# Attention probabilities normalised inside the transposing product: a diagonal of reciprocal sums made by ScalarE in place of VectorE's multiplication

## The chip, the cores and the metric

The kernel runs on one core of a Trainium2 chip. The metric is the device time of one execution in microseconds (us). The engines are named as in the profile: PE is TensorE's matmul part and PEld its weight load, DVE is VectorE, ACT is ScalarE, POOL is GpSimd, SP is the queue that issues DMAs. Each engine works through its own instructions in order and waits on semaphores that others raise.

## The reference, cut to what matters

One encoder layer on 1024 tokens of width 2048: a combined input projection, three head groups (a gated delta rule in two directions, windowed attention with a sink, cross-attention into 256 memory tokens), a gate, an output projection. The change lies in the two attention groups:

```
def windowed_gqa_with_sink(q, k, v, sink):          # 8 query heads, window of 128 on both sides
    s = jnp.einsum('bnqhgd,bnkhd->bnhgqk', qb, kw).astype(F32) * (d ** -0.5)
    s = jnp.where(mask, s, -jnp.inf)
    m = jnp.maximum(jnp.max(s, axis=-1, keepdims=True), sink_l)
    p = jnp.exp(s - m)
    p = p / (jnp.sum(p, axis=-1, keepdims=True) + jnp.exp(sink_l - m))
    o = jnp.einsum('bnhgqk,bnkhd->bnqhgd', p.astype(v.dtype), vw)

def memory_cross_attention(q, k, v):                # 4 heads, 256 memory tokens
    s = jnp.einsum('bshd,bmhd->bhsm', q, k).astype(F32) * (d ** -0.5)
    p = jax.nn.softmax(s, axis=-1)
    return jnp.einsum('bhsm,bmhd->bshd', p.astype(v.dtype), v)
```

## The kernel before, in words

Four stages run one after the other: `front_stage` (projections), `delta_stage` (the delta rule), `attention_stage` (L1407) and `output_stage`. Only `attention_stage` is touched. Everything in it is fp32.

It walks over 8 blocks `h` of 128 queries, and in each block over five units `u`. Units 0 to 3 are windowed attention, two heads each, with 128x384 scores per head. Unit 4 (`LAST`) is the cross-attention: four heads with 128x256 scores. The loop over blocks is written out, so no loop instruction stands between units. Buffers `sm`, `prob`, `ps`, `rsum`, `negm` are doubled by the parity of the unit (`odd`).

The order of the work is written by hand, one list per engine:

- TensorE, per unit (L1745): `scores` of unit u+2 (L1699, or L1704 for the cross-attention unit), `transposes` of unit u (L1718, or L1723): each 128x128 piece of `prob` is turned over into PSUM `tp` by `pe.transpose` with the identity, three pieces per window head, and for the cross-attention unit two rounds of four pieces. Then, once a block, `window_values` of the block before (L1732, after unit 0), `rotate` of the next block's queries (L1684, after unit 1), `memory_values` of the block before (L1741, after unit 2).
- VectorE, per unit (L1640): `maxima` of unit u+1 (L1593 to L1601, or L1603 to L1608), then `probabilities` of unit u: add the sink's exponential to the sum (L1615), reciprocal (L1617 or L1624), multiply `prob` by it, one instruction per head (L1621, two of 128x384; L1628, four of 128x256). After unit 1 come `results` of the block before (L1637) and `queries` of the next block (L1577 to L1584, which wait in the middle for `rotate`), after unit 3 the second `results`.
- ScalarE, per unit (L1551): `exps` of unit u+1 (L1525 and L1527, or L1532), with the sums taken along by `accum_out`, then `take_t` of unit u: two copies of `tp` into `pt_b` (L1545) or `pt_c` (L1548).

Two waits set the pace of a unit: `transposes` waits for `b_p`, which the multiplications raise (for the cross-attention unit all four of them, before its first piece), and `take_t` waits for `b_t`, which the last piece of each half raises. `pe.transpose(out, in, identity)` and `pe.matmul(out, a, b)` both load their second argument as weights and stream the third.

Of the kernel before, what the change touches and what calls it, by code (L numbers as in the profile page):

```python
# [19 lines left out]
ALU = mybir.AluOpType  # L20
ACT = mybir.ActivationFunctionType
# [4 lines left out]
P = 128  # L26
D_MODEL, SEQ, MEM_LEN = 2048, 1024, 256
# [1379 lines left out]
def attention_stage(nc, c, proj, early, mixed, stored):  # L1407
# [6 lines left out]
    BLK, W = SEQ // P, 3 * P  # L1414
    U = 5
    LAST = U - 1
    with ExitStack() as stack:
        n = Names(nc, stack, "at_")
# [8 lines left out]
        q_rope, q_tmp, q_mem = n.sb("q_rope", [P, 2, 4, P]), n.sb("q_tmp", [P, 4, P]), n.sb("q_mem", [P, 2, 4, P])  # L1427
        sm = n.sb("sm", [P, 2, 2, W])
        prob = n.sb("prob", [P, 2, SEQ])
        mx, negm, rsum, diff, sinks = (n.sb(x, [P, 2, 4]) for x in ("mx", "negm", "rsum", "diff", "sinks"))  # L1430
        pt_b, pt_c = n.sb("pt_b", [P, 2, 3, 2, 4, P]), n.sb("pt_c", [P, 2, C_HEADS, P])
        out_b, out_c = n.sb("out_b", [P, 4, P]), n.sb("out_c", [P, 4, P])
        ps = n.ps("ps", [P, 2, 2, HALF])
        tp, po, px = n.ps("tp", [P, 2, HALF]), n.ps("po", [P, HALF]), n.ps("px", [P, HALF])
# [5 lines left out]
        b_s, b_a, b_m, b_n, b_e, b_es, b_d, b_p = (  # L1440
            n.sem(x) for x in ("b_s", "b_a", "b_m", "b_n", "b_e", "b_es", "b_d", "b_p"))
# [8 lines left out]
        def blocks(slot):  # L1450

            for h in range(BLK):
                slot(h, h % 2, h < BLK - 1, 0 if h == 0 else 2 if h == BLK - 1 else 1)

        def after(h, k):

            return h >= k
# [50 lines left out]
        @block.scalar  # L1508
        def _(act):

            for m in range(2):
                act.wait_ge(k_mt, m + 1)
                act.activation(mem_v[:, m], ps[:, 1, m], ACT.Copy).then_inc(k_mk, 1)
            for half in range(2):
                act.wait_ge(k_v, half + 1)
                act.activation(v_rows[:, 1 + 4 * half:5 + 4 * half], tp[:, half].rearrange("p (a n) -> p a n", n=P),
                               ACT.Copy).then_inc(k_vd, 1)

            def exps(h, u, odd, parity):
                if u < LAST:  # L1520
                    act.wait_ge(b_n, h * 9 + (2 * u + 2))
                    if not (h == 0 and u < 2):
                        act.wait_ge(b_t, h * 10 + (2 * u - 2))
                    for i in range(2):
                        act.activation(prob[:, odd, i * W:i * W + W], sm[:, odd, i], ACT.Exp,  # L1525
                                       bias=negm[:, odd, i:i + 1], accum_out=rsum[:, odd, i:i + 1]).then_inc(b_e, 1)
                    act.activation(sinks[:, odd, 0:2], diff[:, odd, 0:2], ACT.Exp).then_inc(b_es, 1)  # L1527
                else:
                    act.wait_ge(b_n, h * 9 + 9)
                    act.wait_ge(b_t, h * 10 + 6)  # L1530
                    for i in range(4):
                        act.activation(prob[:, odd, i * MEM_LEN:(i + 1) * MEM_LEN],  # L1532
                                       ps[:, odd, i // 2, bass.ts(i % 2, MEM_LEN)], ACT.Exp,
                                       bias=negm[:, odd, i:i + 1], scale=rq[:, bass.ds(h, 1), 8 + i],
                                       accum_out=rsum[:, odd, i:i + 1]).then_inc(b_e, 1)

            def take_t(h, u):
                if u == 0 and after(h, 2):
                    act.wait_ge(b_o, h * 2 - 3)
                if u == LAST and after(h, 1):  # L1540
                    act.wait_ge(b_o, h * 2)
                for i in range(2):
                    act.wait_ge(b_t, h * 10 + (2 * u + i + 1))
                    if u < LAST:
                        act.activation(pt_b[:, h % 2, :, i, u], tp[:, i, 0:W].rearrange("p (a n) -> p a n", n=P),  # L1545
                                       ACT.Copy).then_inc(b_td, 1)
                    else:
                        act.activation(pt_c[:, i], tp[:, i].rearrange("p (a n) -> p a n", n=P),  # L1548
                                       ACT.Copy).then_inc(b_td, 1)

            def slot(h, parity, more, w):  # L1551
                for u in range(U):
                    if u < LAST:
                        exps(h, u + 1, (parity + u + 1) % 2, parity)
                    elif more:
                        exps(h + 1, 0, (parity + U) % 2, 1 - parity)
                    take_t(h, u)

            exps(0, 0, 0, 0)
            blocks(slot)  # L1560

        @block.vector
        def _(dve):
# [47 lines left out]
            def probabilities(h, u, odd):  # L1611
                if u < LAST:
                    dve.wait_ge(b_e, h * 12 + (2 * u + 2))
                    dve.wait_ge(b_es, h * 4 + (u + 1))
                    dve.tensor_tensor(rsum[:, odd, 0:2], rsum[:, odd, 0:2], sinks[:, odd, 0:2], ALU.add).then_inc(b_d, 1)  # L1615
                    dve.wait_ge(b_d, h * 9 + (2 * u + 1))
                    dve.reciprocal(rsum[:, odd, 0:2], rsum[:, odd, 0:2]).then_inc(b_d, 1)  # L1617
                    dve.wait_ge(b_d, h * 9 + (2 * u + 2))
                    for i in range(2):
                        part = prob[:, odd, i * W:i * W + W]  # L1620
                        dve.tensor_scalar(part, part, rsum[:, odd, i:i + 1], None, ALU.mult).then_inc(b_p, 1)  # L1621
                else:
                    dve.wait_ge(b_e, h * 12 + 12)
                    dve.reciprocal(rsum[:, odd], rsum[:, odd]).then_inc(b_d, 1)  # L1624
                    dve.wait_ge(b_d, h * 9 + 9)
                    for i in range(4):
                        part = prob[:, odd, i * MEM_LEN:(i + 1) * MEM_LEN]
                        dve.tensor_scalar(part, part, rsum[:, odd, i:i + 1], None, ALU.mult).then_inc(b_p, 1)  # L1628

            def results(h, parity, which):  # L1630

# [8 lines left out]
            def slot(h, parity, more, w):  # L1640
                for u in range(U):
                    if u < LAST:
                        maxima(h, u + 1, (parity + u + 1) % 2, w)
                    elif more:
                        maxima(h + 1, 0, (parity + U) % 2, NEXT_WINDOW(h))
                    probabilities(h, u, (parity + u) % 2)
                    if h > 0 and u == 1:
                        results(h - 1, 1 - parity, 0)
                    if more and u == 1:
                        queries(h + 1, 1 - parity)  # L1650
                    if h > 0 and u == 3:
                        results(h - 1, 1 - parity, 1)
# [11 lines left out]
        def _(pe):  # L1664
# [43 lines left out]
            def transposes(h, u, odd):  # L1708
                for i in range(2):
                    if u < LAST:  # L1710
                        pe.wait_ge(b_p, h * 12 + (2 * u + i + 1))
                    else:
                        pe.wait_ge(b_p, h * 12 + 12)
                    if not (h == 0 and u == 0):
                        pe.wait_ge(b_td, h * 10 + (2 * u + i - 1))
                    if u < LAST:
                        for kc in range(3):
                            last = pe.transpose(tp[:, i, bass.ts(kc, P)], prob[:, odd, i * W + kc * P:i * W + (kc + 1) * P],  # L1718
                                                c["ident"][:])
                    else:  # L1720
                        for head in range(C_HEADS):
                            at = head * MEM_LEN + i * P
                            last = pe.transpose(tp[:, i, bass.ts(head, P)], prob[:, odd, at:at + P], c["ident"][:])  # L1723
                    last.then_inc(b_t, 1)

            def window_values(h):
# [211 lines left out]
def program(nc, args, out):  # L1938
# [5 lines left out]
    with ExitStack() as stack:  # L1944
# [21 lines left out]
        for name in shapes:  # L1966
# [6 lines left out]
            ("cw", [P, 1]), ("sink", [P, 2, 4]), ("rot", [P, P]), ("half_ones", [P, 2]), ("pair_ones", [P, P]))}  # L1973
        delta_stage(nc, c, proj, gate_rows, cols, args, mixed, stored, kv_scratch, early)
        attention_stage(nc, c, proj, early, mixed, stored)
        held.close()
        output_stage(nc, c, mixed, args["w_out"], args["x"], out)
# [97 lines left out]
```

## Time and profile before

| what | us |
|---|---|
| three runs | 2289.95, 2303.8, 3636.28 |
| their median | 2303.8 |
| the profiled execution | 2288.83 |
| its span | 2286.8 |
| attention stage in it | about 1747 to 1912 |

The span is the time from the first to the last instruction of the program on the core; the profiled execution's own time is 2.0 us more. Times in rows are counted from the start of the span. A row of a timeline has the start, the length of a run of equal instructions, the engine, the line, the operation, output and inputs, shapes and the count, and in brackets the idle time of the engine just before it and what ended it. A row of groups has the count, the busy time in us, the mean length of one in ns, then the idle time before them. Rows of equal instructions that overlap count as one stretch.

### The profile page before, as it was taken

The numbers are of one execution on the slowest core, as the hardware profiler recorded it, in microseconds if no ns is written. First come the engines' busy times: TensorE is split into PE (matmuls) and PEld (weight loads), VectorE is DVE, ScalarE is ACT, GpSimd is POOL, SyncE is SP. The second block draws the span as 40 slices with busy tenths as digits, with TensorE's granted clock in tenths as the row PEclk, the third lists the DMA queues.
The fourth block names the chain that finished last, engine by engine and source line by source line (L and its number), as shares of the span: only waits on it lengthen the run. The fifth ranks groups of instructions, "written<-read, shape, count | busy, mean of one in ns | idle before, by whom it ended". The sixth has DMA issues, their size and how long they took to land. (4 is left out here: it accounts for less than half of the span.)

```text
span 2286.8 us, 28447 instructions
## 1 busy us (share of the span) xinstructions
PE 2148.4 (94%) x11264; PEld 1790.1 (78%) x11264; DVE 1058.0 (46%) x1834; ACT 667.9 (29%) x1019; POOL 336.6 (15%) x208
## 2 busy tenths in 40 slices
PE   6999999999999999999994999999997886999998
PEld 6788888888888888888873888888885554888887
DVE  7764354353353311221315666666655885322222
ACT  6511111111111101111205455555544665211111
POOL 4300000000000000000003455555521000000000
PEclk9999999999999999999997999999999997999999
DMA  6521221221212221222203131111111226434432
GB/s 226 191 92 65 73 83 55 83 81 57 83 67 70 83 83 55 83 70 68 66 28 122 47 124 66 65 65 66 47 66 55 67 76 226 176 136 165 140 128 92
DMA packets 78866, 210.87 MB, mean 92 GB/s; under 512 B 7328, under 2 KB 33056, under 8 KB 74560
## 3 DMA queue, kind: packets, MB, share of 16 engines
q1 hardware_dynamic: 69232, 174.57, 23.0%
q0 software_dynamic: 9552, 35.19, 3.9%
q8 instruction: 53, 0.87, 0.2%
q14 instruction: 29, 0.24, 0.0%
HBM read 165.11 MB, written 44.63 MB: 92 GB/s over the span
## 5 line engine op out<-in xcount | busy, mean ns | idle before, releaser
L73 PE MATMUL pr_acc<-x_hi,pr_w_lo 128*128 128x512 f32 (+1 forms) x1760 | 675.9, 384 | 26.2 <-DVE pr_w_lo L432 23.4
L74 PE MATMUL pr_acc<-x_lo,pr_w_hi 128*128 128x512 f32 (+1 forms) x1760 | 674.4, 383 | 0.0
L75 PE MATMUL pr_acc<-x_hi,pr_w_hi 128*128 128x512 f32 (+1 forms) x1760 | 674.4, 383 | 0.0
L73 PEld LDWEIGHTS pr_acc<-x_hi,pr_w_lo 128*128 128x128 f32 x1760 | 334.4, 190 | 91.7 <-issue 24.3
L74 PEld LDWEIGHTS pr_acc<-x_lo,pr_w_hi 128*128 128x128 f32 x1760 | 334.4, 190 | 63.6 <-issue 0.2
L75 PEld LDWEIGHTS pr_acc<-x_hi,pr_w_hi 128*128 128x128 f32 x1760 | 334.3, 190 | 63.6
L348 ACT ACTIVATE pr_w_hi<-pr_w_raw 128x1024 fp32r<-128x1024 f32 x118 | 124.8, 1059 | 749.3 <-PE pr_acc L75 729.4
L533 DVE TENSOR_TENSOR pr_padded<-pr_acc,pr_rstd 128x512 f32<-128x512 f32 x82 | 56.5, 692 | 518.5 <-PE pr_acc L75 518.4
L73 PE MATMUL ou_acc<-ou_w_hi,ou_m_lo 128*128 128x512 f32 x512 | 200.5, 392 | 18.7 <-DVE ou_w_lo L1870 18.7
L74 PE MATMUL ou_acc<-ou_w_lo,ou_m_hi 128*128 128x512 f32 x512 | 200.2, 391 | 0.0
L75 PE MATMUL ou_acc<-ou_w_hi,ou_m_hi 128*128 128x512 f32 x512 | 200.2, 391 | 0.0
L256 POOL DMA_DIRECT2D proj_scratch<-pr_res x49 | 26.1, 533 | 1010.1 <-DVE pr_res L556 829.4
L1870 DVE TENSOR_TENSOR ou_w_lo<-ou_w_raw,ou_w_hi 128x2048 fp32r<-128x2048 f32 x32 | 73.3, 2292 | 199.7 <-ACT ou_w_hi L1837 199.7
L432 DVE TENSOR_TENSOR pr_w_lo<-pr_w_raw,pr_w_hi 128x1024 fp32r<-128x1024 f32 x118 | 148.0, 1290 | 0.2 <-ACT pr_w_hi L348 0.2
L1837 ACT ACTIVATE ou_w_hi<-ou_w_raw 128x2048 fp32r<-128x2048 f32 x32 | 61.3, 1916 | 261.9 <-PE ou_acc L75 259.0
L73 PEld LDWEIGHTS ou_acc<-ou_w_hi,ou_m_lo 128*128 128x128 f32 x512 | 96.8, 189 | 38.9 <-ACT ou_m_hi L1842 18.8
L545 DVE SCALAR_TENSOR_TENSOR pr_conv<-pr_padded,pr_head_taps,pr_conv 128x1024 f32<-128x1024 f32 x96 | 123.3, 1285 | 3.4
L74 PEld LDWEIGHTS ou_acc<-ou_w_lo,ou_m_hi 128*128 128x128 f32 x512 | 96.8, 189 | 20.3
L75 PEld LDWEIGHTS ou_acc<-ou_w_hi,ou_m_hi 128*128 128x128 f32 x512 | 96.8, 189 | 20.2
L1240 PE MATMUL dl_ring<-dl_wt,dl_mt 128*128 128x128 f32 x768 | 104.4, 285 | 8.4 <-DVE dl_wt L1063 8.4
L1240 PEld LDWEIGHTS dl_ring<-dl_wt,dl_mt 128*128 128x128 f32 x768 | 94.2, 194 | 20.1 <-DVE dl_wt L1063 12.0
L1069 DVE TENSOR_TENSOR dl_dt<-dl_ring,dl_dt 128x256 f32<-128x256 f32 x192 | 78.7, 411 | 44.7 <-PE dl_ring L1246 42.2
(245 smaller groups left out, 2507.9 us busy)
## 6 DMA issues: line engine op xcount, KB each, us to landing
pr_w_raw<-in_w_in SPq DMA_DIRECT2D x118, 512.0 KB, 5.2
ou_w_raw<-in_w_out SPq DMA_DIRECT2D x32, 1024.0 KB, 5.0
proj_scratch<-pr_res POOLq DMA_DIRECT2D x49, 512.0 KB, 5.2
dl_qk<-proj_scratch SPq DMA_DIRECT2D x8, 1024.0 KB, 4.9
dl_grow<-gate_rows SPq DMA_DIRECT2D x8, 1024.0 KB, 7.5
ou_x_in<-in_x SPq DMA_DIRECT2D x8, 1024.0 KB, 7.3
out<-ou_res POOLq DMA_DIRECT2D x8, 1024.0 KB, 4.7
pr_res<-in_x_t SPq DMA_DIRECT2D x11, 512.0 KB, 6.0
```

Of the source, the lines that this page charges most:

```text
L73: pe.matmul(out, w_lo, x_hi, start=first, stop=False)
L74: pe.matmul(out, w_hi, x_lo, start=False, stop=False)
L75: return pe.matmul(out, w_hi, x_hi, start=False, stop=last)
L256: pool.dma_start(proj[bass.ds(first + j, 1)].rearrange("a p n -> p (a n)"), gate_raw if kind == "g" else res[:, j % 2]).then_inc(s_st, 16)
L348: return act.activation(w_hi[:, b], w_raw[:, b], ACT.Copy).then_inc(s_hi, 1)
L432: dve.tensor_tensor(w_lo[:, b], w_raw[:, b], w_hi[:, b].bitcast(F32), ALU.subtract).then_inc(s_lo, 1)
L533: dve.tensor_tensor(body[:, bass.ts(h, HALF)], acc[:, bank + h], rstd[:, bass.ts(h, HALF)], ALU.mult).then_inc(s_taken, 1)
L545: dve.scalar_tensor_tensor(conv[:], src, w, conv[:], ALU.mult, ALU.add).then_inc(s_tap, 1)
L1069: dve.tensor_tensor(left, as_blocks(ring[:, b, 0:2 * P], LEVELS[level]), left, ALU.add).then_inc(s_id, 1)
L1240: last = pe.matmul(ring[:, b, bass.ts(i, P)], mt[:, 2 * b + i], d[:, 2 * b + i], start=True, stop=True)
L1837: act.activation(w_hi[:, q % 2], w_raw[:, q % 2], ACT.Copy).then_inc(w_h, 1)
L1870: dve.tensor_tensor(w_lo[:, q % 2], w_raw[:, q % 2], w_hi[:, q % 2].bitcast(F32), ALU.subtract).then_inc(w_l, 1)
```

## The change

The multiplication of `prob` by the reciprocal sums goes from VectorE. ScalarE builds, for each head, a 128x128 matrix `diag` with the reciprocal sums of its 128 queries on the diagonal: a copy of the identity with a scale per partition. TensorE turns `prob` over by a full product with `diag` in place of a transposition with the identity, so that pieces come out both turned and normalised. The semaphore `b_p` is now raised by ScalarE. In ScalarE's list the new step stands first in each unit, ahead of the exponentials of the next unit.

```
+        diag = n.sb("diag", [P, 2, 4, P])
...
+            def reciprocals(h, u, odd):
+
+                act.wait_ge(b_d, h * 9 + (2 * u + 2 if u < LAST else 9))
+                for i in range(2 if u < LAST else 4):
+                    act.activation(diag[:, odd, i], c["ident"][:], ACT.Copy, scale=rsum[:, odd, i:i + 1]).then_inc(b_p, 1)
...
             def slot(h, parity, more, w):
                 for u in range(U):
+                    reciprocals(h, u, (parity + u) % 2)
                     if u < LAST:
                         exps(h, u + 1, (parity + u + 1) % 2, parity)
...
                     dve.reciprocal(rsum[:, odd, 0:2], rsum[:, odd, 0:2]).then_inc(b_d, 1)
-                    dve.wait_ge(b_d, h * 9 + (2 * u + 2))
-                    for i in range(2):
-                        part = prob[:, odd, i * W:i * W + W]
-                        dve.tensor_scalar(part, part, rsum[:, odd, i:i + 1], None, ALU.mult).then_inc(b_p, 1)
...
                     dve.reciprocal(rsum[:, odd], rsum[:, odd]).then_inc(b_d, 1)
-                    dve.wait_ge(b_d, h * 9 + 9)
-                    for i in range(4):
-                        part = prob[:, odd, i * MEM_LEN:(i + 1) * MEM_LEN]
-                        dve.tensor_scalar(part, part, rsum[:, odd, i:i + 1], None, ALU.mult).then_inc(b_p, 1)
...
-                            last = pe.transpose(tp[:, i, bass.ts(kc, P)], prob[:, odd, i * W + kc * P:i * W + (kc + 1) * P],
-                                                c["ident"][:])
+                            last = pe.matmul(tp[:, i, bass.ts(kc, P)], prob[:, odd, i * W + kc * P:i * W + (kc + 1) * P],
+                                             diag[:, odd, i], start=True, stop=True)
...
-                            last = pe.transpose(tp[:, i, bass.ts(head, P)], prob[:, odd, at:at + P], c["ident"][:])
+                            last = pe.matmul(tp[:, i, bass.ts(head, P)], prob[:, odd, at:at + P], diag[:, odd, head],
+                                             start=True, stop=True)
```

## Rows read from the trace of the kernel before

**Rows 1.** Stage: length; PE, PEld, DVE, ACT, POOL busy; TensorE clock; DMA share, GB/s

```profile
1744.00:1912.00 168.00, 132.23 (x704) 80.73 (x704) 131.15 (x436) 100.07 (x309) 0.34 (x2) 0.93 0.27 78
```

**Rows 2.** Timeline of TensorE over one block, unit 2 to the next block's unit 2

```profile
1784.20 0.88 PE L1718 MATMUL at_tp<-c_ident,at_prob 128*128 128x128 f32 x6 [1.99 <-DVE at_prob L1621]
1784.92 1.95 PE L1741 MATMUL at_px<-at_pt_c,at_mem_v 128*128 128x128 f32 x16
1786.80 0.92 PE L1699 MATMUL at_ps<-e_k_pad,at_q_rope 64*128 64x384 f32 x4
1787.64 0.88 PE L1718 MATMUL at_tp<-c_ident,at_prob 128*128 128x128 f32 x6
1788.45 0.92 PE L1699 MATMUL at_ps<-e_k_pad,at_q_rope 64*128 64x384 f32 x4
1790.63 1.09 PE L1723 MATMUL at_tp<-c_ident,at_prob 128*128 128x128 f32 x8 [1.27 <-DVE at_prob L1628]
1791.65 0.92 PE L1699 MATMUL at_ps<-e_k_pad,at_q_rope 64*128 64x384 f32 x4
1792.83 0.88 PE L1718 MATMUL at_tp<-c_ident,at_prob 128*128 128x128 f32 x6 [0.26 <-DVE at_prob L1621]
1793.64 2.80 PE L1732 MATMUL at_po<-at_pt_b,at_v_rows 128*64 128x512 f32 x12
1796.36 0.92 PE L1699 MATMUL at_ps<-e_k_pad,at_q_rope 64*128 64x384 f32 x4
1797.21 0.87 PE L1718 MATMUL at_tp<-c_ident,at_prob 128*128 128x128 f32 x6
1797.92 1.02 PE L1684 MATMUL at_px<-e_q_in,at_rot_q 128*128 128x512 f32 x2
1798.78 1.89 PE L1704 MATMUL at_ps<-e_kvt,at_q_mem 128*128 128x256 f32 x8
1802.65 0.88 PE L1718 MATMUL at_tp<-c_ident,at_prob 128*128 128x128 f32 x6 [1.98 <-DVE at_prob L1621]
```

**Rows 3.** Groups of the stage by line, both engines: turning, memory values, multiplication, copies

```profile
L1718 PE MATMUL at_tp<-c_ident,at_prob 128*128 128x128 f32 x192 | 28.8, 288 | 18.4 <-DVE at_prob L1621 18.4
L1741 PE MATMUL at_px<-at_pt_c,at_mem_v 128*128 128x128 f32 x128 | 19.7, 319 | 0.0
L1621 DVE TENSOR_SCALAR at_prob<-at_prob,at_rsum 128x384 f32<-128x384 f32 x64 | 24.0, 417 | 1.2
L1628 DVE TENSOR_SCALAR at_prob<-at_prob,at_rsum 128x256 f32<-128x256 f32 x32 | 9.1, 349 | 0.3
L1545 ACT ACTIVATE at_pt_b<-at_tp 128x384 f32<-128x384 f32 x64 | 27.9, 488 | 17.3 <-PE at_tp L1718 17.3
```

**Rows 4.** Timeline of ScalarE in the delta stage: 128x128 with a value per partition

```profile
1220.16 4.78 ACT L769 ACTIVATE dl_dec<-dl_dec,dl_negc 128x128 f32<-128x128 f32 x16
```

**Rows 5.** Timeline of ScalarE in the block of Rows 2

```profile
1786.04 0.56 ACT L1532 ACTIVATE at_prob<-at_ps,at_negm,e_rq 128x256 f32<-128x256 f32 x1 [0.39 <-DVE at_negm L1608]
...
1788.23 0.87 ACT L1545 ACTIVATE at_pt_b<-at_tp 128x384 f32<-128x384 f32 x2
...
1791.38 1.09 ACT L1548 ACTIVATE at_pt_c<-at_tp 128x512 f32<-128x512 f32 x2 [0.64 <-PE at_tp L1723]
1792.35 0.62 ACT L1525 ACTIVATE at_prob<-at_sm,at_negm 128x384 f32<-128x384 f32 x1
...
1793.64 0.86 ACT L1545 ACTIVATE at_pt_b<-at_tp 128x384 f32<-128x384 f32 x2
```

**Rows 6.** Timeline of VectorE before unit 2's turning: rotated queries, multiplication

```profile
1798.98 0.69 DVE L1581 TENSOR_TENSOR at_q_tmp<-at_px,e_sin 128x512 f32<-128x512 f32 x1 [0.82 <-PE at_px L1684]
...
1802.18 0.75 DVE L1621 TENSOR_SCALAR at_prob<-at_prob,at_rsum 128x384 f32<-128x384 f32 x2
```

**Rows 7.** Busy time by stretch (columns of Rows 1): memory values, three blocks

```profile
1803.00:1805.00 2.00, 2.00 (x20) 2.00 (x19) 1.86 (x6) 1.62 (x7) 0.00 (x0) 1.00 0.00 0
...
1822.00:1825.00 3.00, 3.00 (x16) 3.00 (x16) 1.83 (x7) 2.70 (x9) 0.00 (x0) 0.50 0.02 5
```

## The prediction

> **What bounds the kernel now.** Start with the busy time by stretch for the attention stage, the only one touched [rows 1]. Over 168 us PE is busy 132, DVE 131, ACT 100: two engines near 80%, neither full, so shares don't say which sets the end. The reader must go to the order of the work, and TensorE's timeline of one block gives it [rows 2]. From unit 2's turning at 1784.20 to the same place in the next block, 1802.65, a block takes 18.45 us. I call the five turnings X0 to X4 by unit. Read the brackets: PE has three idle gaps that something else ends, 1.99 (1.98 in the next block) before X2, 1.27 before X4, 0.26 before X0, all ended by DVE's multiplication of `prob`. They add to 3.5 us. All else follows back to back, so PE is on the path everywhere but in these gaps, which are legs through DVE (and, before it, ACT).
>
> The chain of waits at the end of the span lies in the output stage. It cannot start before the attention stage has stored its results, so a microsecond lost or won per block is one in the total.
>
> **The change part by part.**
>
> 1. *The multiplications go from DVE.* 64 of 417 ns and 32 of 349 ns, 24.0 + 9.1 = 33.1 us of DVE's busy time, 4.1 a block [rows 3]. That would be the gain if DVE set the block's length. It counts only where it shortens a leg into one of the three gaps.
>
> 2. *Turning becomes a full product.* The group of turnings shows how many records one call leaves: 8 blocks x 4 units x 6 pieces = 192 calls and 192 records. `memory_values` is a full fp32 product of the same form, 128x128 by 128x128, in 8 x 8 = 64 calls, and leaves 128 records [rows 3]. So a product is two passes where a transposition is one. The pace of the passes is alike: 16 of the product take 1784.92 to 1786.80, 1.88 us, 0.1175 each; six transpositions take 0.71 to 0.81, 0.118 to 0.135 each [rows 2]. New turning of a window unit: 12 x 0.1175 = 1.41, of the cross-attention unit 16 x 0.1175 = 1.88, against 0.71 to 0.81 and 1.02. The extra PE work is some 0.65 x 4 + 0.86 = 3.45 us a block, about as much as all three gaps hold.
>  The Trainium skill ("TensorE: Matmul & The Clock Gate", section Terms) says that the transposing mode is four times faster for FP32, where the two rows here show a factor of two. By the page a product would cost 0.47 us, which the last rival prices.
>
> 3. *Diagonals are made by ACT.* The nearest row is a 128x128 activation with a pointer operand per partition: 16 in 4.78 us [rows 4]; with one of 0.40 at the end that is 4.38 / 15 = 0.292 each. The row has an exponential with a bias, the change a copy with a scale; I take the same. Bounds: 0.20 if the operand and the function cost something there, 0.37 if reading the same identity costs more. A block needs 4 x 2 + 4 = 12 diagonals, 3.5 us, 28 in all; ACT has 68 idle us in the stage [rows 1], so its share has room, but the step is a wait at the head of its queue: behind it stand the next unit's exponentials and this unit's copies, and PE waits for the diagonal, the next turning for the copies, DVE for the sums.
>
> 4. *The legs, gap by gap.* I add 0.05 us for a hand-over (1802.18 + 0.42 for the first multiplication, PE starts at 1802.65 [rows 2, 3, 6]).
>  - X2: from `rotate` at 1797.92 to X2 at 1802.65, 4.73. DVE waits 0.82 for `rotate` [rows 6], then finishes the next block's queries, the maxima of unit 3 and the reciprocals, then multiplies 0.42 before X2. The diagonal takes 0.40 in its place. The leg keeps its length; it begins later, since X1 ahead of it is longer. A gap of 2 us stays.
>  - X4: from X3's start to X4's start, now 2.99 (1787.64 to 1790.63). New: X3's 12 passes with the last one's end, 11 x 0.1175 + 0.275 = 1.57; hand-over 0.05; ACT's second copy, 0.87 - 0.49 = 0.38 more [rows 3, 5]; then four diagonals, 3 x 0.292 + 0.40 = 1.28; hand-over 0.05. Sum 3.33, so +0.34 where PE alone asks +0.60: the gap shrinks from 1.27 to about 1.1.
>  - X0: from X4's start, now 2.20. New: 15 x 0.1175 + 0.275 = 2.04, hand-over 0.05, second copy 0.49 (1791.38 to 1792.35 is 0.97 for two) [rows 5], a diagonal 0.40, hand-over 0.05: 3.03, so +0.83.
>  - X0 to `window_values`: 0.81 becomes 1.41, +0.60. X1 to `rotate`: 0.71 to 1.41, +0.70. X2 to `memory_values`: 0.72 to 1.41, +0.69.
>
>  Sum: 0.34 + 0.83 + 0.60 + 0.70 + 0.69 - 0.02 = +3.14 a block, 18.45 to 21.6. Eight blocks: +25.1 us. DVE's busy time falls from 131 to 98 us and turns into waiting.
>
> 5. *What hides nothing.* ACT's own list, were the products free: from X2 to X4 it makes the rest of 2 diagonals, unit 3's exponentials 1.29 (1792.35 to 1793.64), two copies 0.78, 2 diagonals 0.58, four exponentials 2.19 (1786.04 to 1788.23), two copies 0.78, four diagonals 1.28 [rows 4, 5]. Counted from the first diagonal, 0.45 ahead of X2, this is 0.58 + 1.29 + 0.78 + 0.58 + 2.19 + 0.78 + 1.28 + 0.05 - 0.45 = 7.1, against 6.43 now; from X4 to X0 likewise exponentials, two copies and a diagonal, 1.29 + 0.97 + 0.40 - 0.11 (the overlap of the last diagonal, 0.40 - 0.29) = 2.55 against 2.20. So even with PE's extra at nothing a block gains no time: about +1.0. That is the sum's lower end from PE's side: +8 us, 2297.
>  No DMA is moved. SP's loads and stores wait on the same results and have slack.
>
> Against the profiled execution's own time, 2288.83 (span 2286.8 and 2.0 around it), the sum gives 2288.8 + 25.1 = 2313.9. The median shown, 2303.8, is the middle of three runs of which one took 3636; the lowest, 2289.95, agrees with the profiled one. If the next runs sit around that median instead, the same sum gives 2329. I forecast **2314 us**.
>
> **The clock.** The mean granted clock of the stage is 0.93 [rows 1]: at two levels, 1 and 0.5, 0.07 x 168 / 0.5 = 23.5 us lie at the lower. The memory values of one block ran at 1.00, those of the next at 0.50 [rows 7], after a gap of 2 us before X2 in both. Gone altogether, that gives back at most half, 11.8: 2302. If instead all blocks fall, with longer turnings in them, I estimate from 1.88 us of memory values and 1.41 of X2, doubled in three more blocks, +10: 2324. The gap before X2 stays, PE's share rises from 80% to some 85%: I leave the clock as it is.
>
> **Rivals.**
> - *The gaps pay for it (not slower).* If DVE's shorter list closes all three gaps, PE alone sets the block: 18.45 - 3.5 + 3.45 = 18.4, and the time is 2288. For it: all three brackets name the very multiplication that goes. Against: the gap before X2 holds a leg through `rotate`, the queries and the maxima in which the diagonal replaces the multiplication one for one. It decides at that gap: it must fall from 2 us to nothing.
> - *DVE sets the pace and the product costs what a transposition does*: 33.1 us back, 2256. Against: two records per product, and ACT's list above. This is the only way to faster by over 2%, almost.
> - *Products free, ACT binds*: 2297, as in 5.
> - *Products cost four passes.* Each 3 x 0.1175 = 0.35 dearer, 32 a block, 256 in all: 90 us, less the 2 us of shrinking gaps, 2377. That is what the page's rule would do; the record counts speak against it.
> - *The clock*: 2302 or 2324, above.
>
> **How the numbers follow.** Forecast 0.64, clock 2302 0.10, clock 2324 0.10, gaps pay 0.06, ACT binds 0.04, four passes 0.03, DVE sets the pace 0.01, others 0.02. The unknown prices: a pass at 0.107 to 0.135 moves a block by -0.6 to +1.0, a diagonal at 0.20 to 0.37 by about -0.5 to +0.4, so 2305 to 2325; with the clock's ends, the spread of the runs and a little of ACT's case, 2298 to 2332. Left out: gaps pay, four passes, DVE, part of ACT binds, others. Two per cent, 46 us, is about what a measurement of this kernel can tell from no change; the forecast's +1.1% is inside, four passes are out above, with some of the clock's tail: faster 0.01, same 0.94, slower 0.05.
>
> **What would show it.** Right: turnings with two records per piece at 0.1175 us a pass; a block of about 21.6 us at full clock; gaps before X2 near 2 us and before X4 near 1.1, both now ended by ACT's diagonal; DVE's busy time in the stage near 98, ACT's near 128, PE's up by some 27. Wrong: one or four records per piece, a block under 19, a gap before X2 under 1 us, or a diagonal far from 0.3 us.

## The result, and the profile after

The changed kernel takes 2324.28 us (median of 4 runs, 2315.66 to 2326.67), the one before 2297.14 (median of 4); the ratio is 1.0107, with a 95% interval of 1.0075 to 1.0138. The forecast was 2314, with 2298 to 2332 as range: slower by about one per cent, as it came. Each kernel with four or more runs shows two times some 9 to 14 us apart, the longer of which goes in the profiled executions with a stretch of the delta stage that no edit touches, at a granted clock of 0.50 where it is 1.00 in the shorter, so that times are compared like with like (longer with longer, shorter with shorter). The stretch of the kernel before, then of the kernel after (columns of [rows 1]):

```profile
1700.00:1710.00 10.00, 10.00 (x92) 10.00 (x92) 3.40 (x9) 3.21 (x6) 0.00 (x0) 1.00 0.14 51
```

```profile
1700.00:1710.00 10.00, 10.00 (x48) 10.00 (x49) 2.12 (x5) 2.11 (x2) 0.00 (x0) 0.50 0.17 54
...
1758.00:1949.00 191.00, 162.00 (x960) 114.27 (x960) 100.72 (x339) 127.08 (x404) 0.35 (x2) 0.95 0.23 68
```

The profiled execution takes 2325.33 (span 2323.3), 36.5 more than the one before. The attention stage begins 11.6 us later, 1758.76 for 1747.16, and 9.8 of these arise in and around that stretch; the stage itself takes 188.9 in place of 162.7: **+26.3 us in the stage**, where the forecast had +25.1. The last row answers to [rows 1]: DVE's busy time goes from 131 to 101, ACT's from 100 to 127, PE's from 132 to 162 (forecast 98, 128 and some 27 more).

TensorE's timeline of one block after, from X2 to X2 (as in [rows 2]):

```profile
1799.66 1.60 PE L1718 MATMUL at_tp<-at_diag,at_prob 128*128 128x128 f32 x12 [1.96 <-ACT at_diag L1542]
1801.10 1.95 PE L1742 MATMUL at_px<-at_pt_c,at_mem_v 128*128 128x128 f32 x16
...
1803.83 1.60 PE L1718 MATMUL at_tp<-at_diag,at_prob 128*128 128x128 f32 x12
1805.36 0.92 PE L1699 MATMUL at_ps<-e_k_pad,at_q_rope 64*128 64x384 f32 x4
1807.17 2.05 PE L1723 MATMUL at_tp<-at_diag,at_prob 128*128 128x128 f32 x16 [0.90 <-ACT at_diag L1542]
...
1810.20 1.60 PE L1718 MATMUL at_tp<-at_diag,at_prob 128*128 128x128 f32 x12
1811.74 2.79 PE L1733 MATMUL at_po<-at_pt_b,at_v_rows 128*64 128x512 f32 x12
...
1815.31 1.60 PE L1718 MATMUL at_tp<-at_diag,at_prob 128*128 128x128 f32 x12
1816.75 1.02 PE L1684 MATMUL at_px<-e_q_in,at_rot_q 128*128 128x512 f32 x2
...
1821.46 1.60 PE L1718 MATMUL at_tp<-at_diag,at_prob 128*128 128x128 f32 x12 [1.97 <-ACT at_diag L1542]
```

The block is 21.80 us (1799.66 to 1821.46), was 18.45. Every turning has doubled its count, x12 for x6 and x16 for x8. Of the three gaps of [rows 2], the one before X0 has no bracket any more, the one before X4 is 0.90 for 1.27, and the one before X2 stands at 1.96. The brackets that are left name ACT's diagonal. That name alone says little: the wait stands where it was, and only its last link has another engine.

That link on ScalarE and, before it, on VectorE, in the same block (timelines, ACT first):

```profile
1805.47 0.49 ACT L1552 ACTIVATE at_pt_b<-at_tp 128x384 f32<-128x384 f32 x1 [0.18 <-PE at_tp L1718]
1805.86 1.26 ACT L1542 ACTIVATE at_diag<-c_ident,at_rsum 128x128 f32<-128x128 f32 x4
...
1809.76 0.68 ACT L1542 ACTIVATE at_diag<-c_ident,at_rsum 128x128 f32<-128x128 f32 x2
...
1821.01 0.69 ACT L1542 ACTIVATE at_diag<-c_ident,at_rsum 128x128 f32<-128x128 f32 x2 [3.57 <-DVE at_rsum L1625]
```

```profile
1817.81 0.69 DVE L1589 TENSOR_TENSOR at_q_tmp<-at_px,e_sin 128x512 f32<-128x512 f32 x1 [1.54 <-PE at_px L1684]
...
1820.81 0.17 DVE L1625 RECIPROCAL at_rsum<-at_rsum 128x2 f32<-128x2 f32 x1
```

Read the leg into X2 from them: `rotate` ends at 1816.75 + 1.02 = 1817.77, DVE starts on it at 1817.81 and reaches the reciprocal only at 1820.81, ACT the diagonal at 1821.01, PE X2 at 1821.46. ACT was idle for 3.57 us before that, so it isn't ACT's work that holds X2; it is `rotate`, and then the queries and maxima that stand ahead of the sums in DVE's list.

X0 still follows ACT, though no bracket says so: ACT's first diagonal for it, 0.39 long by the groups below, starts at 1809.76 and so ends at 1810.15, and X0 starts at 1810.20. The same 0.05 lies between the end of the four diagonals (1805.86 + 1.26 = 1807.12) and X4 (1807.17).

Groups of the stage after, answering to [rows 3]:

```profile
L1718 PE MATMUL at_tp<-at_diag,at_prob 128*128 128x128 f32 x384 | 54.1, 293 | 16.1 <-ACT at_diag L1542 15.2
L1542 ACT ACTIVATE at_diag<-c_ident,at_rsum 128x128 f32<-128x128 f32 x96 | 32.1, 392 | 25.4 <-DVE at_rsum L1625 25.3
L1742 PE MATMUL at_px<-at_pt_c,at_mem_v 128*128 128x128 f32 x128 | 18.6, 307 | 0.0
L1723 PE MATMUL at_tp<-at_diag,at_prob 128*128 128x128 f32 x128 | 18.0, 299 | 8.6 <-ACT at_diag L1542 8.6
```

192 calls leave 384 records: two passes a product.

### The profile page after: what moved, and what is told of

It is laid out like the page before. It is cut to its first block and busy times, and to the rows that moved or that the text cites. A ratio compares the mean times of both kernels' runs of the same rounds, so it can differ in the third digit from the quotient of the medians.

```text
span 2323.3 us, 28959 instructions
## 1 busy us (share of the span) xinstructions
PE 2189.1 (94%) x11520; PEld 1834.6 (79%) x11520; DVE 1030.0 (44%) x1738; ACT 696.1 (30%) x1115; POOL 338.2 (15%) x208
## 5 line engine op out<-in xcount | busy, mean ns | idle before, releaser
L1246 PEld LDWEIGHTS dl_ring<-dl_dt,dl_wt 128*128 128x128 f32 x768 | 95.2, 198 | 7.5 <-issue 7.5
```

Source lines behind the costliest of these rows:

```text
L1246: last = pe.matmul(as_blocks(ring[:, b, bass.ts(i, P)], LEVELS[level]), zz[:, 2 * b + i], left_d(parity, 2 * b + i, 1, level), start=True, ...
```

## The experiments

My theory: a block is a chain of PE's own work and three legs; the second passes cost about 2.8 us of it and the diagonals at the head of ACT's list about 0.9, the two overlap by a little, and DVE's saved 33 us buy nothing because the leg into X2 keeps its length. The rivals are that the products alone, or ACT alone, make the whole loss, and that DVE's shorter list is worth time somewhere. With each kernel stands its block, X2 to X2 at full clock, read from TensorE's timeline.

### The product alone

The kernel before, with the product in place of the transposition, and DVE's multiplications kept. The window unit's edit (the cross-attention unit has the same):

```
-                            last = pe.transpose(tp[:, i, bass.ts(kc, P)], prob[...], c["ident"][:])
+                            last = pe.matmul(tp[:, i, bass.ts(kc, P)], prob[...], c["ident"][:], start=True, stop=True)
```

> The kernel before, with its multiplications left on VectorE and each transposition replaced by a full product with the identity. Theory (TensorE's second pass is the cost): 12 passes in place of 6 per window unit, 16 in place of 8 for the cross-attention unit, 3.45 us a block; the gap before X2 stays at 2.0, the one before X4 shrinks from 1.27 to about 0.7 and the one before X0 closes, so a block at full clock takes 18.45 + 3.45 - 0.6 - 0.26 = 21.0 us, the execution is about 20 us longer than before. Rival 1 (the diagonal in ScalarE's queue is the cost): turning was waiting anyway, the block stays near 18.5 and the time within 3 us of before. Rival 2 (VectorE sets the pace): VectorE's list is unchanged, so again 18.5.

Measured: ratio 1.0059 (1.0036 to 1.0083), like with like +18 us. The block, 1823.52 to 1844.79, is 21.27:

```profile
1823.52 1.60 PE L1718 MATMUL at_tp<-c_ident,at_prob 128*128 128x128 f32 x12 [1.98 <-DVE at_prob L1621]
...
1830.68 2.05 PE L1723 MATMUL at_tp<-c_ident,at_prob 128*128 128x128 f32 x16 [0.55 <-DVE at_prob L1628]
...
1844.79 2.13 PE L1718 MATMUL at_tp<-c_ident,at_prob 128*128 128x128 f32 x12 [1.99 <-DVE at_prob L1621]
```

So the second passes alone cost 2.82 us a block, where the whole change costs 3.35, and both rivals, which had 18.5, are out. X3 to X4 is unchanged (the gap gives what PE takes, 1.27 to 0.55), and X2's gap is what it was. A product with the identity takes what one with the diagonal takes, 1.60 for 12 passes.

### The diagonals alone

The kernel after, with PE's transposition by the identity back in place of the product: the diagonal is made and waited for, but not used, and the normalisation is left out. The window unit's edit (the cross-attention unit has the same):

```
-                            last = pe.matmul(tp[:, i, bass.ts(kc, P)], prob[...], diag[:, odd, i], start=True, stop=True)
+                            last = pe.transpose(tp[:, i, bass.ts(kc, P)], prob[...], c["ident"][:])
```

> The kernel after, with ScalarE's diagonals and their waits kept, but turning by transposition with the identity, so that the normalisation of the probabilities is left out. Theory: TensorE's work is that of before, ScalarE's list binds from X2 to X0, a block takes 18.45 + 1.0 = 19.4 us, the execution about 8 us more than before. Rival 1 (the diagonal is the cost): the block stays at the 21.8 us of the changed kernel. Rival 2 (VectorE sets the pace): with 3.7 us of multiplications gone a block falls to about 15, the execution 25 to 30 us under before.

Measured: ratio 1.0032 (1.0004 to 1.006), like with like +9 us; the block, 1798.29 to 1817.64, is 19.35:

```profile
1798.29 0.88 PE L1718 MATMUL at_tp<-c_ident,at_prob 128*128 128x128 f32 x6 [1.96 <-ACT at_diag L1542]
...
1803.38 0.92 PE L1699 MATMUL at_ps<-e_k_pad,at_q_rope 64*128 64x384 f32 x4 [0.78 <-ACT at_prob L1533]
1805.30 1.09 PE L1723 MATMUL at_tp<-c_ident,at_prob 128*128 128x128 f32 x8 [1.00 <-ACT at_diag L1542]
1807.84 0.87 PE L1718 MATMUL at_tp<-c_ident,at_prob 128*128 128x128 f32 x6 [0.60 <-ACT at_diag L1542]
...
1817.64 1.27 PE L1718 MATMUL at_tp<-c_ident,at_prob 128*128 128x128 f32 x6 [1.96 <-ACT at_diag L1542]
```

With DVE free of 33 us and PE's work as before, the block is still 0.90 longer: ACT's list binds around X4 and X0. That refutes both "DVE sets the pace" and "the product alone". (Part of the 9 us is clock: five of its eight memory values ran at the lower clock, three in the kernel before.) The two parts make 2.82 + 0.90 = 3.72 where the change has 3.35. The 0.37 lie in two stretches. X3 to X4 grows by 0.01 with the product, by 0.58 with the diagonals, by 0.35 with both; X4 to X0 by 0.63, 0.34 and 0.83. There the one's wait hides part of the other's work. No leg of the changed kernel is shorter than with the product alone by more than 0.03 us (X1 to X2, 6.15 for 6.18): that is all that DVE's shorter list buys.

### The diagonal behind the exponentials

The kernel after, with the new step second in each of ACT's units.

```
-                    reciprocals(h, u, (parity + u) % 2)
                     if u < LAST:
                         exps(h, u + 1, (parity + u + 1) % 2, parity)
                     elif more:
                         exps(h + 1, 0, (parity + U) % 2, 1 - parity)
+                    reciprocals(h, u, (parity + u) % 2)
                     take_t(h, u)
```

> The kernel after, with ScalarE's diagonals of a unit placed behind the next unit's exponentials and ahead of this unit's copies. Theory (the diagonal's place in ScalarE's queue is on the leg into every gap): each leg takes in one set of exponentials, 1.3 us for window units and 2.2 for the cross-attention unit; the gaps before X2, X4 and X0 grow by about 1 us each, 1.3 for X4, and one of 0.5 opens before X3; a block goes from 21.8 to about 25.9 us, the execution by 32 us against the changed kernel. Rival (only TensorE's passes count, ScalarE has room): 21.8.

Measured: one run, 2362.35, against 2303.31 for the kernel before (median of 4). The block, 1810.10 to 1835.97, is 25.87:

```profile
1810.10 1.60 PE L1718 MATMUL at_tp<-at_diag,at_prob 128*128 128x128 f32 x12 [2.97 <-ACT at_diag L1542]
...
1814.76 1.60 PE L1718 MATMUL at_tp<-at_diag,at_prob 128*128 128x128 f32 x12 [0.42 <-ACT at_diag L1542]
...
1819.39 2.05 PE L1723 MATMUL at_tp<-at_diag,at_prob 128*128 128x128 f32 x16 [2.18 <-ACT at_diag L1542]
...
1823.70 1.60 PE L1718 MATMUL at_tp<-at_diag,at_prob 128*128 128x128 f32 x12 [1.41 <-ACT at_diag L1542]
...
1835.97 2.93 PE L1718 MATMUL at_tp<-at_diag,at_prob 128*128 128x128 f32 x12 [2.97 <-ACT at_diag L1542]
...
1873.89 3.48 PE L1723 MATMUL at_tp<-at_diag,at_prob 128*128 128x128 f32 x16 [2.18 <-ACT at_diag L1542]
```

Four turnings of the five now wait for the diagonal, with the exponentials ahead of it in the queue, and a block costs 4.07 us more than the change. Of the two places the head of the list is the better one for the step. The last row shows a second cost: X4 at the lower clock, 3.48 for 2.05, in five of the eight blocks.

### Each diagonal made twice

The kernel after; a spare copy of each diagonal is made ahead of the one that is used.

```
+        diag2 = n.sb("diag2", [P, 2, 4, P])
...
                 for i in range(2 if u < LAST else 4):
+                    act.activation(diag2[:, odd, i], c["ident"][:], ACT.Copy, scale=rsum[:, odd, i:i + 1])
                     act.activation(diag[:, odd, i], c["ident"][:], ACT.Copy, scale=rsum[:, odd, i:i + 1]).then_inc(b_p, 1)
```

> The kernel after, with every diagonal made twice (once into a spare buffer that nothing reads, then as before): 12 more activations a block at 0.292, 3.5 us of ScalarE. Theory (only what stands on the legs into the gaps counts: one more ahead of X2 and X0, four more ahead of X4, and then ScalarE's own list from X2 to X4): the gap before X4 goes from 0.90 to about 2.1, 0.4 opens before the scores ahead of it, the other two grow by 0.3 each; a block goes from 21.8 to about 24.0, that is by 2.2 of the 3.5. Rivals: ScalarE has room and nothing moves, 21.8; or ScalarE sets the whole block, 25.3.

Measured: one run, 2353.45, 28 us above the changed kernel's profiled 2325.33, like with like. No block ran at full clock throughout, so the legs are read one by one:

```profile
1877.69 1.60 PE L1720 MATMUL at_tp<-at_diag,at_prob 128*128 128x128 f32 x12
...
1884.13 1.71 PE L1720 MATMUL at_tp<-at_diag,at_prob 128*128 128x128 f32 x12 [2.25 <-ACT at_diag L1544]
...
1889.93 1.60 PE L1720 MATMUL at_tp<-at_diag,at_prob 128*128 128x128 f32 x12
1894.44 2.63 PE L1725 MATMUL at_tp<-at_diag,at_prob 128*128 128x128 f32 x16 [2.06 <-ACT at_diag L1544]
```

X1 to X2 is 6.44 where the change has 6.15, which is +0.29; X3 to X4 is 4.51 for 3.34, +1.17. Only one and four diagonals of the doubled work lie on these legs: 0.29 each, the price taken from [rows 4]. The legs came as expected. The total came out higher than blocks of 24.0 would make it, 28 us for 18; the rows of X4 (2.63 here, 3.64 elsewhere, 2.05 at full clock) show most of the rest: behind the longer gap before X4 its passes ran, in part or in full, at the lower clock.

### The sums of unit 2 made earlier, in the kernel after

If X2 waits for DVE's list and not for DVE's load, taking unit 2's sums ahead of the results and queries must close that gap.

```
-                    probabilities(h, u, (parity + u) % 2)
+                    if u != 2:
+                        probabilities(h, u, (parity + u) % 2)
+                    if u == 1:
+                        probabilities(h, 2, (parity + 2) % 2)
                     if h > 0 and u == 1:
                         results(h - 1, 1 - parity, 0)
```

> The kernel after, with one edit in VectorE's list: the sum and reciprocal of unit 2 come before the results of the block before and the next block's queries, not after them and unit 3's maxima. Theory (the 2 us before X2 are the leg through rotate, queries and maxima, which no longer stands ahead of the diagonal): the gap before X2 goes from 1.96 to under 0.3; part comes back before the scores of the next block's unit 1, since ScalarE's list is then nearly full; a block falls from 21.8 to about 20.5, the execution by about 9 us against the changed kernel, still 14 above before. Rival (X2 waits for something else, or the gap moves whole to the next turning): 21.8.

Measured: ratio to the kernel before 1.0041 (1.0016 to 1.0067), like with like +12 us; the block, 1807.37 to 1827.80, is 20.43:

```profile
1807.37 1.50 PE L1721 MATMUL at_tp<-at_diag,at_prob 128*128 128x128 f32 x12
...
1811.44 1.60 PE L1721 MATMUL at_tp<-at_diag,at_prob 128*128 128x128 f32 x12
1813.73 0.92 PE L1702 MATMUL at_ps<-e_k_pad,at_q_rope 64*128 64x384 f32 x4 [0.68 <-ACT at_prob L1533]
1815.64 2.05 PE L1726 MATMUL at_tp<-at_diag,at_prob 128*128 128x128 f32 x16 [1.00 <-ACT at_diag L1542]
...
1827.80 1.50 PE L1721 MATMUL at_tp<-at_diag,at_prob 128*128 128x128 f32 x12
```

X2 has no bracket any more, so the gap was the list's order. The block is 1.37 us shorter than the changed kernel's 21.80; from X3 to X4 0.86 comes back (4.20 for 3.34), 0.68 of it as a wait of the scores for ACT's exponentials. The change stays behind the kernel before even so.

### The same edit in the kernel before

The edit of the last experiment, on the kernel with transpositions and DVE's multiplications.

> The kernel before with the same edit in VectorE's list: unit 2's sum, reciprocal and multiplications come ahead of the results and the queries. Theory: the gap before X2 closes from 2.0 to under 0.2, some comes back before X3 (0.4) and in front of the next block's scores, a block falls from 18.45 to about 17.2 and the execution by about 8 us under before, which would make it the fastest of all. Rival (VectorE's list sets the pace): it has the same instructions, so the block stays at 18.45 and the time at that of before.

Measured: ratio 0.991 (0.9879 to 0.9941), median 2277.46, like with like -12 us. It is the fastest kernel of the study. The block, 1798.64 to 1815.94, is 17.30:

```profile
1798.64 0.82 PE L1721 MATMUL at_tp<-c_ident,at_prob 128*128 128x128 f32 x6
...
1802.40 0.88 PE L1721 MATMUL at_tp<-c_ident,at_prob 128*128 128x128 f32 x6 [0.31 <-DVE at_prob L1621]
1804.42 0.92 PE L1702 MATMUL at_ps<-e_k_pad,at_q_rope 64*128 64x384 f32 x4 [1.14 <-ACT at_prob L1532]
1806.06 1.09 PE L1726 MATMUL at_tp<-c_ident,at_prob 128*128 128x128 f32 x8 [0.72 <-DVE at_prob L1628]
1808.26 0.88 PE L1721 MATMUL at_tp<-c_ident,at_prob 128*128 128x128 f32 x6 [0.26 <-DVE at_prob L1621]
...
1815.94 0.82 PE L1721 MATMUL at_tp<-c_ident,at_prob 128*128 128x128 f32 x6
```

That is 1.15 a block. In the profiled pair the stage is 10.1 us shorter, 152.5 for 162.7, and part of that is clock. Its memory values, from the groups:

```profile
L1744 PE MATMUL at_px<-at_pt_c,at_mem_v 128*128 128x128 f32 x128 | 15.7, 276 | 0.0
```

They take 276 ns each, 319 before [rows 3]: at full clock they take 1.95 in each of the seven blocks that go on to another. In the kernel before three of them fell to the lower clock (3.49, 3.36 and 2.96), and each of these blocks is 1.6 us longer than its neighbours; here one block is 1.3 longer, at X4. So some 3.6 of the 10.1 are clock and 6.5 the order of the list: five whole blocks at 1.16, and 0.8 ahead of and behind them. The pair lies 13.2 us apart; the 3.1 outside the stage have no cause that a run shows.

### ACT's copies of unit 2 earlier, on top of that

Of the gaps that are left the largest, 1.14, waits for ACT. The edit of the last experiment stays, and in ACT's unit 2 the copies of the turned pieces go ahead of the exponentials of unit 3.

```
                 for u in range(U):
+                    if u == 2:
+                        take_t(h, u)
                     if u < LAST:
                         exps(h, u + 1, (parity + u + 1) % 2, parity)
...
-                    take_t(h, u)
+                    if u != 2:
+                        take_t(h, u)
```

> The kernel before with unit 2's sums and multiplications early, as in the run that moved them, and also with ScalarE's copies of unit 2 ahead of unit 3's exponentials, where ScalarE waits anyhow. Theory: after the first edit the block of 17.3 is set by VectorE's list from the queries to X4, so the gap before the next block's scores shrinks from 1.14 to about 0.6 and the one before X4 grows by as much; the block stays at 17.3 and the time at that of the first edit. Rival (ScalarE's list binds from X2 to X4): a block falls by 0.5 to 16.8 and the execution by 4 us more.

Measured: ratio 0.9937 (0.9915 to 0.996), 2288.57 (median of 3), like with like -14 us, and within 2.5 us of the kernel above, whose one run of the longer kind took 2290.89. The block, 1794.55 to 1811.85, is 17.30 again:

```profile
1794.55 0.82 PE L1724 MATMUL at_tp<-c_ident,at_prob 128*128 128x128 f32 x6
...
1799.86 0.92 PE L1705 MATMUL at_ps<-e_k_pad,at_q_rope 64*128 64x384 f32 x4 [0.67 <-ACT at_prob L1532]
1801.97 1.09 PE L1729 MATMUL at_tp<-c_ident,at_prob 128*128 128x128 f32 x8 [1.20 <-DVE at_prob L1631]
...
1811.85 0.82 PE L1724 MATMUL at_tp<-c_ident,at_prob 128*128 128x128 f32 x6
```

The scores wait 0.47 less and X4 waits 0.48 more: a gap in front of a leg that sets the end is slack.

## Why the prediction was right

Step by step, as the prediction put it.

- **The gap before X2 keeps its length.** It did: 1.96 for 1.99. `rotate` to X2 is 4.71, forecast 4.73. The early sums show why: the gap goes when DVE's order changes, and stayed when DVE's load fell by 30 us. This refutes the rival "the gaps pay for it" at the place that it was to be decided.
- **Two passes a product.** 384 records for 192 calls, so four passes are out. (That rival's 2377 is also summed too high: the gaps before X4 and X0, which it would fill, hold 1.53 a block, 12 us and not 2.) The rule of the Trainium skill ("TensorE: Matmul & The Clock Gate", section Terms), that the transposing mode is four times faster for FP32, isn't what these runs show: from X1's start to `rotate` six transpositions take 0.71 [rows 2] and the 12 passes of the same six products 1.44, a factor of two.
- **A diagonal at 0.292.** Four took 1.26, and (1.26 - 0.39) / 3 = 0.29; the doubled diagonals gave 0.29 on each of two legs.
- **The sum of the block.** Forecast 21.6, measured 21.80. X3 to X4 3.34 (forecast 3.33) and X4 to X0 3.03 (3.03) are right, and by the path that was given: X4 and X0 start 0.05 after the diagonal that they wait for. The mis-sized term is the second pass in a window unit: X1 and X2 take 1.44 each, not 1.41, and X0 to `window_values` takes 1.54. There I had put the bare product's 1.41, though the old 0.81 of that stretch [rows 2] already held 0.1 more than X1's 0.71. That is 0.13 + 0.03 + 0.03 = 0.19 of a block, 1.5 us in eight.
- **The gap before X4.** It was put at "about 1.1" and is 0.90. The prediction's own numbers, 1.27 + 0.34 - 0.60, give 1.0, and PE's second pass takes 0.72 there (X3 to the next scores 1.53, was 0.81 [rows 2]), not 0.60. The sum didn't use the gap, as it was made from start to start.
- **Products free, ACT binds.** Put at +1.0 a block, +0.90 measured with the diagonals alone; ACT's list was put at 7.1 from X2 to X4 and 2.55 from X4 to X0, and takes 7.01 and 2.54 there. As a rival it fell, as a lower end it held.
- **The clock left as it is.** The mean of the stage is 0.95, was 0.93. Three of the eight memory values ran at the lower clock (2.89, 3.31 and 2.53 for 1.95), as many as before, and the last X4 did (3.65 for 2.05). Neither of the two clock rivals came; that the median, 2324.28, meets the 2324 of one of them is chance.
- **The base.** The stage grew by 26.3 in the profiled pair, where the sum had 25.1. The other 10 us between 2314 and 2324.28 come from outside the sum: the forecast stood on 2288.83, whose stretch of the delta stage ran at 1.00, and the profiled execution after had it at 0.50. The prediction's range took that in, with its sentence on 2329, but nothing in it says which of the two will come: what sets that stretch's clock from one execution to the next is open.

## What to carry to other kernels

Before moving work from a full engine to an idle one, follow each gap of the pacing engine back to the order of the list that it waits for: here a reordering of one step on DVE won 12 us, where taking 30 us of work from DVE lost over 20. A mode of an engine that does a job in one pass is part of the price when the job is folded into another operation. Measure legs from start to start, and check a new term against a stretch of the same place, not of the same kind.

## What was not expected of the hardware

How easily the clock falls in this stage. Behind gaps of 2.18 and 2.17 us before X4, its 16 passes took 3.48 and 3.64 in the two kernels with more waiting, against 2.05 behind a gap of 0.90. A window inside the first, in the diagonal behind the exponentials, has a granted clock of 0.51 (columns of [rows 1]), near the lower of two levels, and the row below it is X4 of the second, each diagonal made twice:

```profile
1874.00:1877.00 3.00, 3.00 (x15) 3.00 (x16) 0.00 (x0) 0.60 (x1) 0.00 (x0) 0.51 0.42 122
```

```profile
1841.19 3.64 PE L1725 MATMUL at_tp<-at_diag,at_prob 128*128 128x128 f32 x16 [2.17 <-ACT at_diag L1544]
```

Not every such gap is followed by it: the same X4 took 2.05 behind 2.18 us in one block, above, and with the diagonal behind the exponentials the memory values took 1.95 in five of the six blocks with 2.97 us before X2. With the gap before X2 closed, the memory values behind it kept the full clock in every block, in all three kernels that close it, with the transpositions and with the products. So a gap that is closed can give back more than its own length: some 3.6 us of clock came with it in the profiled pair's stage. By what rule the clock falls or stays, no run here shows.
